# Sliding-window attention: the softmax division moved into a diagonal, the score pass split in two, the evictions redistributed

**Profiler page.** One profiled execution on the slowest core, in us unless ns is written; L12 is line 12 of the kernel. 1 busy time (PEld: TensorE's weight loads), 2 busy tenths in 40 slices (PEclk: granted clock), 3 DMA queues, 4 the chain that ended last, 5 costly groups with the idle time before them and its releaser, 6 DMA issues. The chain is left out here.

```text
span 2181.0 us, 44768 instructions
## 1 busy us (share of the span) xinstructions
PE 2010.5 (92%) x15352; PEld 1500.6 (69%) x15352; DVE 1414.5 (65%) x2127; ACT 999.4 (46%) x1499; POOL 676.7 (31%) x469
## 2 busy tenths in 40 slices
PE   5999989898589999998969989899999999999998
PEld 4788867687345555554558875588788888878786
DVE  7888638634578888887845539647655555475564
ACT  5111247302368788887832018624333333343234
POOL 1333311130000000000034645434444444454543
PEclk8999999998699999999978999999999999999999
DMA  7643114324999989999952310121333233274233
GB/s 284 235 169 126 36 61 151 119 87 195 402 420 421 404 318 409 421 422 422 375 223 87 97 53 2 40 79 37 102 115 101 90 110 98 78 249 149 83 130 121
DMA packets 100476, 410.05 MB, mean 188 GB/s; under 512 B 10444, under 2 KB 21548, under 8 KB 75436
## 3 DMA queue, kind: packets, MB, share of 16 engines
q1 hardware_dynamic: 81100, 366.53, 44.1%
q10 hardware_dynamic: 13968, 23.07, 2.9%
q0 software_dynamic: 5328, 19.40, 2.3%
HBM read 357.53 MB, written 51.43 MB: 188 GB/s over the span
## 5 line engine op out<-in xcount | busy, mean ns | idle before, releaser
L1737 PE MATMUL moe_hu<-places,acc_sq 128*32 128x256 f32 x5120 | 315.2, 387 | 23.8 <-DVE acc_sq L1656 20.0
L1634 DVE COPY places<-places 128x2048 f32 x243 | 269.3, 1135 | 92.4 <-PE moe_hu L1737 56.6
L1737 PEld LDWEIGHTS moe_hu<-places,acc_sq 128*32 128x32 f32 x5120 | 158.6, 111 | 139.9 <-issue 35.7
L1634 ACT ACTIVATE places<-places 128x2048 f32 (+1 forms) x121 | 197.4, 1631 | 37.1 <-DMA places<-in_w 11.4
L2605 PE MATMUL ff_bank<-xh,ff_u_hi 128*128 128x512 f32 x480 | 189.5, 395 | 8.8 <-DVE x_res L3086 5.5
L2567 POOL TENSOR_TENSOR ff_u_lo<-ff_sums,ff_u_hi 128x512 fp32r<-128x512 f32 x120 | 166.4, 1398 | 91.9 <-ACT ff_u_hi L2733 91.9
L2567 POOL TENSOR_TENSOR ff_u_lo<-ff_raw,ff_u_hi 128x512 fp32r<-128x512 f32 x90 | 125.5, 1394 | 217.8 <-ACT ff_u_hi L2733 217.8
L2605 PE MATMUL ff_bank<-xh,ff_u_lo 128*128 128x512 f32 x480 | 188.5, 393 | 0.0
L2605 PE MATMUL ff_bank<-xl,ff_u_hi 128*128 128x512 f32 x480 | 188.3, 392 | 0.0
L1645 ACT ACTIVATE places<-places 128x2048 f32 x80 | 153.1, 1913 | 41.1 <-PE moe_y L1748 33.0
L1748 PE MATMUL moe_y<-places,moe_at 128*32 128x256 f32 x2560 | 154.9, 383 | 2.5 <-ACT moe_at L1782 2.5
(11 more groups left out here) (495 smaller groups left out, 4569.7 us busy)
## 6 DMA issues: line engine op xcount, KB each, us to landing
places<-in_w SPq DMA_DIRECT2D x192, 1024.0 KB, 16.2
ff_raw<-in_w_up SPq DMA_DIRECT2D x44, 512.0 KB, 3.6
blk_scratch<-x_res SPq DMA_DIRECT2D x56, 256.0 KB, 4.0
mid_w_raw<-in_w_qkv SPq DMA_DIRECT2D x24, 512.0 KB, 3.5
in_w_raw<-in_w_in SPq DMA_DIRECT2D x23, 512.0 KB, 3.6
xbc<-in_w_ada SPq DMA_DIRECT2D x20, 512.0 KB, 8.1
y_scratch<-moe_ysb ACTq DMA_DIRECT2D x80, 128.0 KB, 6.9
ff_raw<-in_w_down SPq DMA_DIRECT2D x16, 512.0 KB, 3.5
```

Source lines behind the costliest of these rows:

```text
L1634: m = e.activation(to, src, ACT.Copy) if k == "act" else e.tensor_copy(to, src)
L1737: m = e.matmul(hu[u % 2][rows(j), 0:2 * FW].rearrange("p (a f) -> p a f", a=2), xt[:, t, rows(u)], w[:, :, FW * j:FW * (j + 1)], start=(t ...
```

**Starting point.**

| what | value |
|---|---|
| time, median of 3 runs | 2186.91 us (2184.02 to 2188.26) |
| time of the profiled execution | 2184.02 us |
| its span in the profile | 2181.0 us |
| share of the span busy: TensorE, VectorE, ScalarE, GpSimd | 92%, 65%, 46%, 31% |
| attention stage, first score pass to last exponential | 1299.2 to 1395.2 us |
| busy from 1321 to 1397 us (76 us): TensorE, VectorE, ScalarE, GpSimd | 71.18, 70.98, 70.19, 48.83 us |
| granted TensorE clock from 1321 to 1397 us | 1.00 of full speed |
| the same from 1296 to 1310 us | 0.68 |

**Computes.**

```python
def sliding_window_sink_attention(h, w_in, sinks, w_out):   # T 1024, 16 query heads, 4 KV heads, head dim 64, L 128
    ...
    kw, vw = with_prev(k), with_prev(v)                     # keys and values of the block before and of the block itself
    s = jnp.einsum('bnqhgd,bnkhd->bnhgqk', qb, kw, preferred_element_type=jnp.float32) * (HEAD_DIM ** -0.5)
    dist = (L + jnp.arange(L))[:, None] - jnp.arange(2 * L)[None, :]
    band = (dist >= 0) & (dist < SWA_WINDOW)
    ...
    s = s - slopes[:, :, None, None] * dist.astype(jnp.float32)
    s = jnp.where(mask[None, :, None, None], s, -jnp.inf)
    sink = sinks.astype(jnp.float32).reshape(N_KV_HEADS, GQA_GROUP)[:, :, None, None]
    m = jnp.maximum(jnp.max(s, axis=-1, keepdims=True), sink)
    p = jnp.exp(s - m)
    denom = jnp.sum(p, axis=-1, keepdims=True) + jnp.exp(sink - m)
    o = jnp.einsum('bnhgqk,bnkhd->bnqhgd', p / denom, vw.astype(jnp.float32))
    return o.reshape(B, T, ATTN_Q_DIM).astype(h.dtype) @ w_out
```

**Change tried.** GpSimd no longer multiplies the probabilities by the inverse sums. It multiplies the identity by them, four diagonal matrices a KV head (128x512 elements), and TensorE's transposes become matrix products of the probabilities with these diagonals, which turn and divide at once. On VectorE the score pass becomes one `scalar_tensor_tensor` for the four heads of a KV head, written to SBUF, and a `tensor_reduce` takes the four maxima from there; the small operations on the sums are done for both KV heads at once. Of the turned tile of the first KV head ScalarE evicts the half of the block before and VectorE that of the block itself; the whole tile of the second goes to ScalarE. The low part of the output is taken an iteration later, at the loop's head.

```diff
@@ -2170,17 +2170,18 @@
             vtok = qkv[:, V0:V0 + 2, :].rearrange("p k (t d) -> p (k t) d", d=KV_HEADS * HD)
             p = st.sb("p", [P, NP, G4 * 2 * P])
             pt = [self.sq_mid[:, 1, :], self.acc_sq[:, :], st.sb("pt", [P, 2 * HALF])[:, :]]
+            diag = [self.sq_mid[:, 0, 2 * 2 * P:2 * 2 * P + G4 * P], st.sb("diag", [P, G4 * P])[:, :]]
             small = lambda name: st.sb(name, [P, KV_HEADS, G4])
             mx, neg, sums, esink, rden = (small(n) for n in ("mx", "neg", "sums", "esink", "rden"))
             nsink = self.cols[:, COLS["sinks"]].rearrange("p (j h) -> p j h", h=G4)
             sc = [st.ps(f"scores{b}", [P, G4 * 2 * P]) for b in range(2)]
             tp, op = st.ps("turned", [P, 2 * HALF]), st.ps("o", [P, 2 * HALF])
             s_setup, s_vturned, s_vtok = (st.sem(n) for n in ("setup", "v_turned", "vtok"))
-            owner = {"pe": ("scores", "turned", "pv"), "act": ("exp", "pt_even", "o_hi"),
-                     "dve": ("scored", "neg", "shift", "den", "rden", "pt_odd", "o_lo"), "pool": ("normed",)}
+            owner = {"pe": ("scores", "turned", "pv"), "act": ("exp", "pt_prev", "pt_odd", "o_hi"),
+                     "dve": ("scored", "maxed", "neg", "shift", "den", "rden", "pt_cur", "o_lo"), "pool": ("diag",)}
             steps = Steps(st, 8, owner)
             start, done, wait = steps.start, steps.done, steps.wait
-            mask_slopes = [HD ** 0.5 * 2.0 ** (-8.0 * (h + 1) / Q_HEADS) for h in range(Q_HEADS)]
+            mask_slopes = [2.0 ** (-8.0 * (h + 1) / Q_HEADS) for h in range(Q_HEADS)]
             cols = lambda n: slice(n * P, (n + 1) * P)
             keys = lambda n: slice(0 if n else P, 2 * P)
             seen = lambda n: slice(max(n - 1, 0) * P, (n + 1) * P)
@@ -2200,10 +2201,11 @@
                     self.clear_sems(e)
                     for u in range(NU):
                         for j, g in both(u):
-                            wait(e, "rden", g)
+                            wait(e, "rden", u)
+                            wait(e, "turned", g - 2)
                             e.nop(nofuse=True)
-                            a = heads(p[:, g % NP, :])[:, :, keys(u // 2)]
-                            done(e.tensor_tensor(a, a, rden[:, j, :].unsqueeze(2).to_broadcast([P, G4, a.shape[2]]), ALU.mult), "normed")
+                            done(e.tensor_tensor(heads(diag[j % 2]), self.const("ident").unsqueeze(1).to_broadcast([P, G4, P]),
+                                                 rden[:, j, :].unsqueeze(2).to_broadcast([P, G4, P]), ALU.mult), "diag")
 
                 @blk.tensor
                 def _(e):
@@ -2220,20 +2222,20 @@
 
                     def turns(u, i):
                         n, (j, g) = u // 2, both(u)[i]
-                        wait(e, "normed", g)
+                        wait(e, "diag", g)
                         if i:
-                            wait(e, "pt_even", u)
+                            wait(e, "pt_prev", u)
+                            wait(e, "pt_cur", u)
                         else:
                             wait(e, "pt_odd", u - 1)
                         for w in windows(n):
                             for h in range(G4):
-                                m = e.transpose(tp[:, w * HALF + h * P:w * HALF + (h + 1) * P], p[:, g % NP, (2 * h + w) * P:(2 * h + w + 1) * P],
-                                                self.const("ident"))
+                                m = e.matmul(tp[:, w * HALF + h * P:w * HALF + (h + 1) * P], p[:, g % NP, (2 * h + w) * P:(2 * h + w + 1) * P],
+                                             diag[j % 2][:, h * P:(h + 1) * P], start=True, stop=True)
                         done(m, "turned")
 
                     def values(u):
                         n = u // 2
-                        wait(e, "pt_even", u)
                         wait(e, "pt_odd", u)
                         wait(e, "o_lo", u - 2)
                         for w in windows(n):
@@ -2274,10 +2276,10 @@
                             m = e.activation(a, a, ACT.Exp, bias=neg[:, j, h:h + 1], accum_out=sums[:, j, h:h + 1])
                         done(m, "exp")
 
-                    def even(u):
-                        wait(e, "turned", both(u)[0][1])
-                        wait(e, "pv", u - 2)
-                        done(e.activation(pt[u % 2][:, rest(u // 2)], tp[:, rest(u // 2)], ACT.Copy), "pt_even")
+                    def odd(u):
+                        wait(e, "turned", both(u)[1][1])
+                        wait(e, "pv", u - 1)
+                        done(e.activation(pt[2][:, rest(u // 2)], tp[:, rest(u // 2)], ACT.Copy), "pt_odd")
 
                     def high(u):
                         wait(e, "pv", u)
@@ -2289,13 +2291,21 @@
                     exps(0, 0)
                     exps(0, 1)
                     for u in range(NU):
+                        if u:
+                            odd(u - 1)
                         if u + 1 < NU:
                             exps(u + 1, 0)
-                        even(u)
+                        if u // 2 == 0:
+                            steps.skip(e, "pt_prev")
+                        else:
+                            wait(e, "turned", both(u)[0][1])
+                            wait(e, "pv", u - 2)
+                            done(e.activation(pt[u % 2][:, 0:HALF], tp[:, 0:HALF], ACT.Copy), "pt_prev")
                         if u + 1 < NU:
                             exps(u + 1, 1)
                         if u:
                             high(u - 1)
+                    odd(NU - 1)
                     high(NU - 1)
 
                 @blk.vector
@@ -2306,32 +2316,28 @@
                         for h in range(2 * G4 * u, 2 * G4 * (u + 1)):
                             e.scalar_tensor_tensor(bias[:, h, :], dist[:, 0, :], mask_slopes[h], dist[:, 1, :], ALU.mult, ALU.add).then_inc(s_setup, 1)
 
-                    def score(u, i):
-                        n, (j, g) = u // 2, both(u)[i]
+                    def score(u):
+                        n = u // 2
                         wait(e, "scores", u)
-                        wait(e, "turned", g - NP)
-                        for h in range(G4):
-                            m = e.tensor_tensor_reduce(heads(p[:, g % NP, :])[:, h, keys(n)], heads(sc[j % 2][:, :])[:, h, keys(n)],
-                                                       bias[:, G4 * j + h, keys(n)], HD ** -0.5, -BIG, ALU.add, ALU.max, mx[:, j, h:h + 1])
-                        done(m, "scored")
-
-                    def shift(u):
-                        wait(e, "scored", both(u)[1][1])
+                        for j, g in both(u):
+                            wait(e, "turned", g - NP)
+                            done(e.scalar_tensor_tensor(heads(p[:, g % NP, :])[:, :, keys(n)], heads(sc[j % 2][:, :])[:, :, keys(n)], HD ** -0.5,
+                                                        bias[:, G4 * j:G4 * j + G4, keys(n)], ALU.mult, ALU.add), "scored")
+
+                    def maximum(u):
+                        for j, g in both(u):
+                            wait(e, "scored", g)
+                            done(e.tensor_reduce(mx[:, j, :], heads(p[:, g % NP, :])[:, :, keys(u // 2)], AX.X, ALU.max), "maxed")
+                        wait(e, "maxed", both(u)[1][1])
                         done(e.scalar_tensor_tensor(neg[:, pair(u), :], mx[:, pair(u), :], -1.0, nsink[:, pair(u), :], ALU.mult, ALU.min), "neg")
                         wait(e, "neg", u)
                         done(e.tensor_tensor(esink[:, pair(u), :], neg[:, pair(u), :], nsink[:, pair(u), :], ALU.subtract), "shift")
 
-                    def inverse(u, i):
-                        j, g = both(u)[i]
-                        wait(e, "exp", g)
-                        done(e.tensor_tensor(sums[:, j, :], sums[:, j, :], esink[:, j, :], ALU.add), "den")
-                        wait(e, "den", g)
-                        done(e.reciprocal(rden[:, j, :], sums[:, j, :]), "rden")
-
-                    def odd(u):
-                        wait(e, "turned", both(u)[1][1])
-                        wait(e, "pv", u - 1)
-                        done(e.tensor_copy(pt[2][:, rest(u // 2)], tp[:, rest(u // 2)]), "pt_odd")
+                    def inverse(u):
+                        wait(e, "exp", both(u)[1][1])
+                        done(e.tensor_tensor(sums[:, pair(u), :], sums[:, pair(u), :], esink[:, pair(u), :], ALU.add), "den")
+                        wait(e, "den", u)
+                        done(e.reciprocal(rden[:, pair(u), :], sums[:, pair(u), :]), "rden")
 
                     def low(u):
                         wait(e, "o_hi", u)
@@ -2343,24 +2349,22 @@
                     for u in range(2):
                         slopes(u)
                         e.wait_ge(s_setup, 2 * G4 * (u + 1) + 1)
-                        score(u, 0)
-                        score(u, 1)
-                        shift(u)
-                    inverse(0, 0)
```

(24 more changed lines are left out.)

**Outcome.** New time over old: 1.0125, so slower.

The changed kernel took 2215.3 us (median of 4 runs, 2209.28 to 2215.76) against 2186.57 us: slower, ratio 1.0125 with a 95% interval of 1.0108 to 1.0141. The forecast, 2196.5 us and 2190 to 2204 us, had the direction and missed the size.

The account below looks back on a forecast made before the run. VectorE was taken to bound the attention unit: fourteen full units at 0.75 us add 10.5 us, filling costs about 1, the end returns about 2, so about 9.5 us more: 2196.5 us, between 2190 and 2204.

Parts of the forecast that it names:

- The steady course has no slack on three engines, so work added to VectorE lengthens the unit.: Attention's 5.93 us unit: TensorE, ScalarE and VectorE each over 92% busy, VectorE without gaps; net 0.6 us added, with waits perhaps 0.9.
- TensorE does the same number of products.: Turning of the probabilities in the attention: TensorE's product count stays the same; no added time was put on it.
- VectorE's two passes cost 1.7 us more than the fused one, and its unit becomes 6.5 to 6.8 us.: Attention's score pass: four passes of an estimated 4.5 us replace 2.8 us of fused passes in each unit.
- ScalarE stays at about 5.9 us.: Attention unit: ScalarE gets half an eviction more, an estimated 0.5 us, and stays under VectorE's 6.5 to 6.8 us.
- The evictions' new order adds at most small waits.: Attention unit: waits lift the net addition from 0.6 us to perhaps 0.9 us.
- Filling the pipeline and its end give back about 1 us together.: Attention's two ends: filling costs about 1 us; shorter diagonals return about 2 us at the end, where the division is awaited.
- The other side: the reduction at double rate.: Strongest rival: reduction from SBUF takes 0.6 us, VectorE's unit about 5.5, ScalarE sets about 5.9; about 2184 us; no separate chance.

**Why the forecast had the direction and not the size.**

The main cause: a float32 product of 128x128 by 128x128 on TensorE runs as two weight loads and two matrix records, where the transpose that it replaced is one of each. That adds 1.83 us to a unit (one block of 128 queries with two KV heads) of 5.93 us in which TensorE had 0.09 us to spare, and by itself makes the kernel as slow as the whole change: with GpSimd's diagonals and these products alone put into the kernel before, it took 2215.43 us (2187.83 us without them), with the whole change 2215.3 us (2186.57 us without it). Of the 27.1 us by which the attention grew, 24.7 came with these products alone.

The forecast named the direction from VectorE, and in the changed kernel VectorE waits for TensorE. So the right direction doesn't bear out its reason: VectorE's work would have lost time too, but here the loss came from the engine that was said to do the same as before.

- *The steady course has no slack on three engines, so work added to VectorE lengthens the unit.* The first half was right: from 1330 to 1390 us TensorE was busy 58.88 of 60 us, VectorE 58.55, ScalarE 56.01. It held for TensorE as much as for VectorE, and the forecast then priced TensorE at nothing.

- *TensorE does the same number of products.* This step failed. The program does have the same number, but the chip runs eight transposes in 1.02 us and eight float32 products in 1.98 us: sixteen weight loads and sixteen matrix records instead of eight. Two such groups a unit add 1.92 us. With transposes TensorE's pieces add up to 5.84 us (1.02 for each of the two turnings, 1.93 for the scores, 1.87 for the values), 0.09 us less than the unit of the kernel before, where the turning behind the scores also had to wait for VectorE's copy (its end at 1343.74 us, the turning at 1343.89 us). With products they add up to 7.76 us, and that is the unit measured in the changed kernel. Fourteen units of full width make 14 x 1.83, about 25.6 us.

  The trace of the kernel before had shown it. The stage ahead of the attention spreads row sums by products with a diagonal (line 1969: four calls with four products each, 16) and turns tiles with transposes (line 1951: eight calls with eight, 64). Both in its trace, by tile (count, then min/median/max ns):

```profile
L1969 PE MATMUL mid_spread<-mid_diag,consts x32: 271/275/377, 1151.1 to 1223.2; 128*128 128x128 f32 x32
...
L1951 PE MATMUL mid_turned<-consts,qkv x32: 272/273/454, 1113.7 to 1128.5; 128*128 128x128 f32 x32
...
L1951 PE MATMUL mid_turned<-consts,mid_y x32: 270/273/473, 1152.0 to 1179.6; 128*128 128x128 f32 x32
```

  Sixteen products have 32 records, 64 transposes have 64. One record is about as long in both, 275 and 273 ns; only the count tells them apart. The Trainium skill, "FP8 and Floating Point Precision", section "TensorE Precision Notes", says that true FP32 takes four passes through the array. The trace agrees if such a pass takes one clock a column: a product is two records, and the records of the value products, 512 columns each, start 0.43 us apart at a granted clock of 1.00 (2.4 GHz), about two clocks a column. No run here separates the two passes inside a record.

- *VectorE's two passes cost 1.7 us more than the fused one, and its unit becomes 6.5 to 6.8 us.* The unit was right, and without effect on the time. With the transposes put back in the changed kernel the two passes cost 4.65 us a unit from start to start, where the eight fused ones cost 2.76, so 1.9 us more; VectorE was busy 57.95 of 60 us at 6.57 us a unit, and the kernel took 2201.24 us, inside the range that had been forecast from VectorE alone. In the changed kernel TensorE's 7.76 us cover it: with the fused pass put back there, VectorE had 13 us less to do in 60 us and the kernel still took 2216.13 us. The longest sum sets the unit, so the two losses don't add.

- *ScalarE stays at about 5.9 us.* Right: with the transposes and the fused pass put back and one copy of VectorE moved, nothing longer was left; the unit was 5.91 us with ScalarE busy 60.00 of 60 us, and the kernel took 2189.35 us. TensorE's 5.84 us lie just below.

- *The evictions' new order adds at most small waits.* The forecast put waits at 0.3 us a unit. With both the transposes and the fused pass put back, the unit was still 6.63 us (2200.91 us) with no engine full. Moving one copy of VectorE between the score passes of the two KV heads took it to 5.91 us, so it was a loop: scores, eight score passes, the copy behind them, the turning that waits for the copy, and the next scores behind that. In the changed kernel the loop is hidden too: with the scaled passes and the products in it, it is an estimated 7.1 us (2.05 for the scores, 2.28 for the scaled passes, 0.83 for the copy, 1.98 for the turning), below TensorE's 7.76.

- *Filling the pipeline and its end give back about 1 us together.* They didn't: beside 25.6 us of the full units the attention lost another 1.5 us. The traces show at which end. From the first scores to those of the seventh unit the kernel before took 32.37 us, the one with the products alone 35.95, the changed one 38.78: the filling cost 2.8 us beyond the products, where the forecast had 1. From the last scores to the end they took 22.35, 27.05 and 26.63 us. Six turnings at 0.96 us more each would have made 5.8 us there and the changed kernel lost 4.3, so about 1.5 us did come back (forecast: 2). Which part of VectorE's and ScalarE's new order makes the filling longer stays open.

- *The other side: the reduction at double rate.* It did not come: 1.208 us for 1024 elements, as much as a copy of 1024 from PSUM (1.209 us). The Trainium skill, "VectorE: DVE Perf Modes", section "The perf-mode tier table (the rule you actually need)", gives `tensor_reduce` only the 1× rate; this trace agrees.

**What to carry to other kernels.**

When an operation is swapped for another of the same shape, compare how many records the profile shows for one line of the program, and how far apart groups of them start, before comparing the length of one record. Where several engines are full, add up the changed unit for each of them, also for the one that seems to do the same as before; the longest sets the time, and smaller losses, a loop through two orders of issue too, stay hidden behind it until it is removed. Folding a scale into a transpose by a float32 diagonal spares the multiplication elsewhere and doubles the turning on TensorE: here GpSimd's work fell from 3.8 us a unit (two multiplications of 1.9 us) to 2.1 us (two diagonals of 1.04 us), which bought nothing in the steady course.

**What else the runs showed of the hardware.**

VectorE's small operation on the maxima, eight elements a partition, went from a median of 616 ns to 166 ns in the changed kernel; before, it ended 0.02 us after GpSimd's 1.9 us division in the units looked at (1389.56 against 1389.54 us, 1342.13 against 1342.11 us); after, GpSimd was idle at that time. Both engines read only SBUF there. By tile, before and after (min/median/max ns):

```profile
L2320 DVE SCALAR_TENSOR_TENSOR att_neg<-att_mx,cols x16: 166/616/620, 1301.0 to 1388.9; 128x8 f32<-128x8 f32 x16
```

```profile
L2332 DVE SCALAR_TENSOR_TENSOR att_neg<-att_mx,cols x16: 166/166/167, 1308.0 to 1419.7; 128x8 f32<-128x8 f32 x16
```

In the kernel before, the first three of the sixteen, at 1301.03, 1305.93 and 1313.06 us, came while GpSimd was idle, and they took 0.17 us. With the diagonals alone put into that kernel, VectorE's program unchanged, all sixteen took 166 to 167 ns, and GpSimd's shorter instruction had ended before (1378.33 us against a start at 1378.41). That VectorE sat out GpSimd's instruction fits all of these, and was not tried by itself.
